# Seven weight splits of one attention stage on GpSimd instead of VectorE

**Profiler page.** How to read it: one execution, slowest core, us unless ns; L and a number is a source line. 1 busy time by engine, 2 the same in 40 slices (tenths; PEclk the granted TensorE clock), 3 DMA queues, 4 the chain that set the end, 5 groups by cost and what they waited for, 6 DMA issues and landing times.

```text
span 810.7 us, 12475 instructions
## 1 busy us (share of the span) xinstructions
PE 738.9 (91%) x4200; PEld 605.4 (75%) x4200; DVE 489.9 (60%) x1188; ACT 339.6 (42%) x771; POOL 168.0 (21%) x361
## 2 busy tenths in 40 slices
PE   5899988899999999987789999999989999999993
PEld 4677867677877877865577888888777788888882
DVE  6553787987777887878956433445655423333244
ACT  6655565756566576664663311111435111000120
POOL 1333224131212202220012222222230111100111
PEclk9998999999999999999999999999999999999997
DMA  9730312021202003040336422222676443233331
GB/s 283 234 108 27 103 36 85 19 76 35 78 23 91 9 27 79 18 131 27 93 111 198 153 72 71 84 98 84 207 236 211 144 129 87 92 106 103 129 104 39
DMA packets 38001, 81.93 MB, mean 101 GB/s; under 512 B 13824, under 2 KB 14992, under 8 KB 36672
## 3 DMA queue, kind: packets, MB, share of 16 engines
q1 hardware_dynamic: 31104, 61.91, 24.5%
q0 software_dynamic: 6416, 19.31, 7.4%
q10 hardware_dynamic: 432, 0.09, 0.1%
HBM read 59.71 MB, written 21.58 MB: 100 GB/s over the span
## 4 chain that ended last, share of the span: by engine, by line
PE 62%; DVE 14%; ACT 7%; DMA 7%; issue 6%; POOL 2%; SPq 1%; DVEq 0%; ACTq 0%; POOLq 0%
PE bank L1002 43%; PE bank L1022 3%; PE bank L1185 3%; DMA xT<-turned_x 3%; PE bank L1198 2%; DVE probs L1939 2%; PE bank L1036 2%; DVE w_lo L1665 2%; DMA early<-in_w_in 2%; PE bank L1107 2%; PE bank L1108 1%; DVE work L1771 1%; DMA stage<-in_w_out 1%; DMA stage<-in_w_in 1%; DVE idx L1752 1%
## 5 line engine op out<-in xcount | busy, mean ns | idle before, releaser
L1002 PE MATMUL bank<-w_hi,xT 128*128 128x512 f32 (+1 forms) x1040 | 334.9, 390 | 5.2 <-DVE xT L1698 2.6
L1002 PEld LDWEIGHTS bank<-w_hi,xT 128*128 128x128 f32 x1040 | 193.2, 189 | 45.8 <-DMA xT<-turned_x 4.5
L1002 PE MATMUL bank<-w_lo,xT 128*128 128x512 f32 (+1 forms) x520 | 200.0, 385 | 0.0
L1002 PEld LDWEIGHTS bank<-w_lo,xT 128*128 128x128 f32 x520 | 98.3, 189 | 16.6
L1002 PE MATMUL bank<-w_hi,mT 128*128 128x512 f32 x256 | 82.8, 397 | 1.2 <-DVE w_lo L1665 1.2
L1454 ACT ACTIVATE probs<-probs,low 128x128 f32<-128x128 f32 (+7 forms) x60 | 47.8, 801 | 39.4 <-DVE low L1939 39.4
L1185 PE MATMUL bank<-ident,probs 128*128 128x128 f32 (+1 forms) x284 | 44.5, 286 | 16.4 <-ACT probs L1454 16.1
L1002 PEld LDWEIGHTS bank<-w_hi,mT 128*128 128x128 f32 x256 | 48.1, 188 | 13.8 <-DVE w_lo L1665 2.6
L1515 ACT ACTIVATE bank<-bank 128x384 f32<-128x384 f32 (+5 forms) x108 | 48.5, 476 | 21.4 <-PE bank L1108 20.8
L1185 PEld LDWEIGHTS bank<-ident,probs 128*128 128x128 f32 (+1 forms) x284 | 32.6, 143 | 27.4 <-ACT probs L1454 21.4
L1349 ACT CAST mT<-bank 128x512 fp32r<-128x512 f32 x16 | 8.6, 588 | 105.6 <-PE bank L1036 105.6
(11 more groups left out here) (251 smaller groups left out, 1359.5 us busy)
## 6 DMA issues: line engine op xcount, KB each, us to landing
xT<-turned_x SPq DMA_DIRECT2D x34, 512.0 KB, 3.9
stage<-in_w_in SPq DMA_DIRECT2D x40, 256.0 KB, 2.8
turned_x<-xT SPq DMA_DIRECT2D x9, 1024.0 KB, 5.3
xin<-in_x_prompt SPq DMA_DIRECT2D x16, 256.0 KB, 4.0
y_row<-in_x_prompt SPq DMA_DIRECT2D x16, 256.0 KB, 5.1
stage<-in_w_out SPq DMA_DIRECT2D x16, 256.0 KB, 3.1
out<-y_row POOLq DMA_DIRECT2D x16, 256.0 KB, 2.4
early<-in_w_in SPq DMA_DIRECT2D x3, 1024.0 KB, 6.9
```

The costliest lines, as they stand in the source:

```text
L1002: mm = pe.matmul(out, (lo if which == 2 else hi)[:, k, :], (w_lo if which == 1 else w_hi)[slot][:, k, 0:width], start=(i == 0), stop=(i == ...
```

**Timings so far.**

| what | value |
|---|---|
| time, median of 3 runs | 811.21 us (809.44 to 812.86) |
| the profiled execution's own time | 812.21 us |
| its span in the trace | 810.7 us |
| TensorE matmul busy | 738.9 us (91%) |
| VectorE busy | 489.9 us (60%) |
| ScalarE busy | 339.6 us (42%) |
| GpSimd busy | 168.0 us (21%) |
| splits on VectorE of blocks out of `w_in`'s stage buffers, L1665 | 40, 32.0 us in all |

**Computes.**

```python
h = rmsnorm(x, norm_g)
proj = jnp.einsum('btd,de->bte', h, w_in)
rq, rk, rv, rg, aq, ak, av, ag, iq, ik, iw = jnp.split(proj, SPLIT_POINTS, axis=-1)
...
logits = jax.nn.relu(jnp.einsum('bqhd,bld->bqhl', qi, ki))
index = jnp.einsum('bqhl,bqh->bql', logits, wi).astype(jnp.float32)
index = jnp.where(admissible[None], index, -jnp.inf)
top_val, sel = lax.top_k(index, topk)
...
p = jax.nn.softmax(s, axis=-1).astype(v.dtype)
o = jnp.einsum('bqkgn,bqnkd->bqkgd', p, vg)
```

**Change tried.** The product by `g_in` and the difference, one VectorE instruction per split before, become two GpSimd instructions: the first multiplies the stage buffer in place, the second subtracts `w_hi` from it into `w_lo`. GpSimd makes four of the seven splits ahead of its reduction of `any_far`, and three behind it. VectorE keeps the nine splits of the sample's attention, and waits once, ahead of the first of them, for GpSimd's seventh.

```diff
+LATE_BEFORE_FAR = 4
...
-                elif name == "weights":
+                elif name == "weights" and t[0] == SAMPLE:
+                    if t[1] == 0:
+                        dve.wait_ge(w_split, split_no[late_at[NT - 1, AH - 1][-1]])
                     for w, k in late_at[t]:
                         split_w(w, k)
...
+            late_begun = [0]
...
+            def split_late(upto):
+
+                while late_begun[0] < upto:
+                    w, k = late[late_begun[0]]
+                    late_begun[0] += 1
+                    src = raw(item_no[w, k])
+                    pool.wait_ge(w_rounded, split_no[w, k])
+                    step(pool.tensor_scalar(src[:, 0:BW], src[:, 0:BW], g_in[:, k:k + 1], None, ALU.mult))
+                    pool.tensor_tensor(w_lo[SLOT[w]][:, k, :], src[:, 0:BW], w_hi[SLOT[w]][:, k, :].bitcast(F32),
+                                       ALU.subtract).then_inc(w_split, 1)
...
+                if t == SAMPLE:
+                    split_late(LATE_BEFORE_FAR)
                 if searched(t):
                     pool.wait_ge(far_ready, no + 1)
                     pool.partition_all_reduce(any_far, far, P, bass.bass_isa.ReduceOp.max).then_inc(any_ready, 1)
                 if t + 2 < TILES:
                     power_x(t + 2)
+                if t == SAMPLE:
+                    split_late(len([k for h in range(AH) for k in late_at[NT - 1, h]]))
                 if t:
                     store_attended(t - 1)
```

**Forecast.** The prediction took VectorE to bound the kernel in the eighth attention. Holds of 5.1 us less 2.9 us saved gave 2.2 us more, carried to the end: 813.2 us, between 809.0 and 816.5.

**After the run.** New time over old: 1.0062, so slower.

The changed kernel takes 816.39 us (median of 5 runs, 813.9 to 817.11) against 811.21 us; the ratio is 1.0062, with a 95% interval of 1.0046 to 1.0077. That is 5.0 us more (3.7 to 6.2 us).

What follows compares the result with a forecast made beforehand.

Steps and rivals of the forecast that it cites:

- the hold that it counted on: In the eighth attention's search, GpSimd's pairs of instructions hold VectorE's small instructions during the first four splits: 5.1 us added.
- Its sum: Over the eighth attention, 5.1 us of added holds less 2.9 us saved on VectorE: 2.2 us more.
- two small VectorE instructions in the retention: The group_sq instructions took 0.44 and 0.33 us, ending with GpSimd's kd_row; a like instruction takes 0.15 us.
- the pass that marks the taken keys: In the search, the place where the third and fourth splits together were to hold VectorE for 1.3 us.
- GpSimd has that time, and the splits come early enough for the loads and for TensorE: In the eighth attention, GpSimd's two added instructions per split, 2.1 us, were to delay neither loads nor TensorE.
- the chain behind the attention: Behind the eighth attention the chain of waits was to stay the same, carrying 2.2 us to the end.
- A split took 2.9 us, not 2.1: On GpSimd, two 128x512 instructions per split were estimated at 2.1 us, from a product taking 1.04 us.
- The gain: Four splits ahead of the last head's score leave VectorE's path: 4 x 0.67 + 0.21 = 2.9 us saved.
- the tail of the eighth attention: Behind the last head's score, ScalarE's kT_hi was to set the time, so the other three splits give nothing.

**Why the prediction had the time nearly right for a wrong reason.**

The prediction was 813.2 us with a range of 809.0 to 816.5 and a chance of 0.25 for a loss of over 0.5%; 816.39 us was measured, 0.6% slower, just inside the range. That it came so near is luck: the hold that it counted on was a fifth of its size, and a loss that it had not counted took its place. Its sum also had a slip: 811.2 and 2.2 make 813.4, not 813.2.

**The main cause.** Three of the seven splits stand behind GpSimd's reduction over partitions, and GpSimd stands still for 6.61 us ahead of the reduction and 6.98 us behind it. So they were done at 414.9 us, although their rounded blocks were ready by 396.0 us. The load of the cached values for the sample's attention is issued by GpSimd behind them, 7.8 us later than before, and takes 6.5 us instead of 4.8, beside weight loads that the late splits had held back; TensorE waits 3.8 us for it and then runs its products with v_sb at a granted clock of 0.64, 1.5 us longer. With only the first four splits on GpSimd, and the last three back on VectorE, the kernel took 813.72 us, so the last three cost 3.2 us of the 5.0. How much of this goes through v_sb and how much through the held weight loads was not separated: with the store and the load of v_sb put ahead of the last three splits the wait for v_sb went, but these splits ended at 425.4 us, VectorE waited 11.12 us for them, and the kernel took 822.96 us. With all seven ahead of the reduction the last three were done at 401.2 us; the standstill then hit VectorE's choice of keys instead, and the kernel took 817.79 us.

**The step that failed: VectorE held by GpSimd for 5.1 us.** The prediction took two small VectorE instructions in the retention, which ended when a GpSimd instruction ended, and let every split of the search pay so. In the trace after, two instructions were held: a 128x1 step of the search took 0.62 us instead of 0.22, and the addition to top, of 128x8, took 0.72 us instead of 0.17, 0.95 us in all, and only the first of these, 0.40 us, lies ahead of the last score. At the pass that marks the taken keys, where the prediction let VectorE wait, VectorE had begun first and GpSimd's difference took 2.11 us instead of 1.28. So the term of 5.1 us was mis-sized by a factor of five, and the loss came from elsewhere: with the same four pairs on GpSimd, the last three splits back on VectorE and the second load of cached keys one block earlier, the kernel took 810.38 us, less than before.

**The step left out: GpSimd's order and its standstills.** "GpSimd has that time, and the splits come early enough for the loads and for TensorE" missed two things, and the chain behind the attention did not stay the same, as the sum had it: a wait for v_sb came into it. A split took 2.9 us, not 2.1, since the product alone takes 1.57. The weightier one is the standstill. The gaps around the reduction stood in the trace of before; GpSimd's timeline of an earlier attention shows them:

```profile
147.53 0.38 POOL L2256 PARTITION_ALL_REDUCE found<-found  x1 [6.00 <-issue]
154.96 0.18 POOL L2178 TENSOR_SCALAR x_sq<-x_sq 128x1 f32<-128x1 f32 x1 [7.05 <-issue]
```

The view of the reduction's line in the trace of before (durations in ns, first and last start) shows two MODIFY_POOL_CONFIG for each reduction:

```profile
L2256 POOLq MODIFY_POOL_CONFIG  x14: 12/104/112, 104.8 to 365.7; - x14
L2256 POOL PARTITION_ALL_REDUCE found<-found x7: 377/377/1161, 110.6 to 386.5; - x7
```

Before, the last of them started at 365.7 us, right behind GpSimd's last small steps ahead of the search, and GpSimd then waited until 386.4 us for VectorE's counts anyway, so in the eighth attention the standstill was hidden. With the change it started at 392.4 us, behind the fourth split, where nothing hides it. The Trainium skill, "GPSIMD Engine Reference" (2.1 Instruction dispatch), says that the first call to a freshly loaded kernel of GpSimd's library pays a code load of about 6 us, for which the profile shows no instruction. The gaps of 5.7 to 7.2 us marked "issue" ahead of the reductions, in the traces of all the runs, agree; that the gap of 6.7 to 8.0 us ahead of the next arithmetic instruction behind them is the same thing on the way back is likely from its place, but not shown.

**The gain: sized well, and not passed on.** The prediction let 2.9 us leave VectorE's path. VectorE was 2.5 us ahead at the last score, with the 0.40 us hold taken off. But the tail of the eighth attention was not ScalarE's alone: the second load of cached keys waits, in the order in which SyncE issues the loads, behind the weight load that the fourth split frees, and GpSimd made the fourth split 1.2 us later than VectorE had. TensorE turned these keys at 397.18 us, as before (397.36), and the gain was gone. With four splits on GpSimd and the keys loaded one block earlier the kernel took 810.38 us, 3.3 us less than without that step, while the earlier keys alone in the kernel before changed nothing that can be measured (810.91 against 811.59 us, ratio 0.9998, interval 0.9982 to 1.0015). So the 1.8 us that the first four splits cost hang on this order of loads.

**What stays open.** Between the start of the search and the retention the trace accounts for 3.2 us; 5.0 us were timed. The traced execution was the shortest of its five, and its span is only 1.6 us over that of before, so how the other executions lost the rest is not seen. That the first four splits cost 1.8 us (0.3 to 3.2) by themselves is measured, and that an earlier key load takes this away too; in that run's trace the attention ended 0.8 us later and GpSimd's first product of the retention came 0.3 us later, so most of the 1.8 us is not traced.

**What to carry to other kernels.**

Before work is moved to an engine that looks idle, read what kind of instruction stands around the new place in its own order, and where that engine stands still without a wait: a long gap marked "issue" around a special instruction is a price to be paid again at each new crossing that no wait hides. Then ask what stands behind the new work in the same queue (here a DMA issue that TensorE needs) and which loads are released by it. A gain that one engine shows at its last step counts only once the other arms of the same join, here a load in SyncE's order, come earlier too.

**What the runs showed of the hardware that was not expected.**

In these runs GpSimd's standstill behind the reduction starts when the next arithmetic instruction is reached, not when the reduction ends: with the store and the load of v_sb between the reduction and the splits, both DMA issues went out at 407.61 and 408.37 us and the 7.41 us began behind them. So here the DMA issues did not pay it, and the 7.48 us that GpSimd had waited ahead of them for the attention's end did not hide it.

GpSimd's product of 128x512 with a scalar of each partition took 1.57 us, longer than its difference of two tensors of that size, 1.28 us.

How far GpSimd holds VectorE differed here with GpSimd's instruction. The Trainium skill, "SBUF — State Buffer" (Who interferes with whom), says that a VectorE instruction with two SBUF inputs and a GpSimd instruction that reads SBUF block each other fully. During the difference the trace agrees: the addition to top ended at 392.19 us, with GpSimd's difference (392.16). During the product it does not: at 376.97 us a step of the search with two tensor inputs in SBUF took its usual 0.22 us while GpSimd's second product ran from 376.20 to 377.77 us, and the step held at 366.83 ended at 367.45, 0.9 us ahead of GpSimd's first product (366.76 to 368.35). The measurement decides.
